# Eight gate projections: three 256-column passes per weight tile become a 512-column pass and a 256-column pass

### What is the reference?

```python
proj = h @ w_in            # h: 256 x 1024
..., g_mla, g_fox = jnp.split(proj, IN_OFFSETS, axis=-1)   # 1024 + 1024 columns
...
y = jax.nn.sigmoid(g_mla) * (o_mla @ w_o_mla) + jax.nn.sigmoid(g_fox) * (o_fox @ w_o_fox)
```

### Which lines change?

The gate chunks leave `rows` for a new function `wide_tiles`. Each tile of outputs takes a bank of its own. For each of 8 feature tiles, whi goes against the 512 columns of `HX[:, k]` (hi and lo), and wlo against the 256 columns of `Hh`, into the first half of the bank. ScalarE copies the second half (128 x 256) into `GA`, VectorE adds the first half to it, and that frees the bank. On VectorE both adds stand ahead of `after()` and `refill()`.

```diff
+    def wide_tiles(key, src, evac):
+
+        n = NUMBER[key]
+        ensure(n)
+        for nt in range(2):
+            b = bank()
+            emit("wide", n, src, b, nt)
+            if nt == 0:
+                middle()
+            else:
+                st["done"] = n
+            evac(n, b, nt)
+        after()
+        refill(n)
...
     for g in range(8):
-        rows(("in", 9 + g), "mix", evac=lambda n, b, pr, g=g: emit("ev_gate", n, b, g))
+        wide_tiles(("in", 9 + g), "mix", lambda n, b, nt, g=g: emit("ev_gate", n, b, nt, g))
...
-            elif step in ("ev_gate", "ev_vf", "ev_v"):
+            elif step in ("ev_vf", "ev_v"):
                 free[a[1]] = ("a_ev", (a[0], 0))
+            elif step == "ev_gate":
+                free[a[1]] = ("v_gate", (a[0], a[2]))
...
             elif step == "ev_gate":
-                n, b, g = a
-                on.wait_ge("t_mm", (n, 0))
-                e.activation(pair(GA, 2 * g), PS[:, b, :], ACT.Copy).then_inc(*up("a_ev", (n, 0)))
+                n, b, nt, g = a
+                on.wait_ge("t_mm", (n, nt))
+                e.activation(GA[:, 2 * g + nt, :], PS[:, b, T:2 * T], ACT.Copy).then_inc(*up("a_part", (n, nt)))
...
             elif step == "gates":
                 i, = a
-                on.wait_ge("a_ev", (NUMBER[("in", 16)], 0))
+                on.wait_ge("v_gate", (NUMBER[("in", 16)], 1))
...
+            elif step == "ev_gate":
+                n, b, nt, g = a
+                on.wait_ge("a_part", (n, nt))
+                e.tensor_tensor(GA[:, 2 * g + nt, :], PS[:, b, 0:T], GA[:, 2 * g + nt, :], ALU.add).then_inc(
+                    *up("v_gate", (n, nt)))
```

### What did one profiled run look like?

The page is one execution under the profiler, slowest core; times in us unless marked ns, Lnnn a source line. Parts: engine busy times, 40 slices in busy tenths (PEclk is TensorE's granted clock), DMA queues, the critical chain, the costliest instruction groups (busy, mean ns, idle before and its releaser), DMA issues.

```text
span 1006.4 us, 16631 instructions
## 1 busy us (share of the span) xinstructions
PE 996.4 (99%) x6640; PEld 894.9 (89%) x6640; DVE 719.6 (72%) x1224; ACT 600.0 (60%) x1011; POOL 0.4 (0%) x5
## 2 busy tenths in 40 slices
PE   8999999999999999999999999999999999999997
PEld 7899999998888888999999888888999899888886
DVE  4898888878888888887658665655766558565552
ACT  4678665647665656867647545554666546555453
POOL 0000000000000000000000000000000000000000
PEclk8999999999999999999999999999999999999999
DMA  9965668545556664563325556555553337555521
GB/s 365 366 241 204 243 230 299 197 164 192 201 197 247 214 246 168 210 209 127 126 88 220 201 203 204 172 181 202 217 189 134 126 105 252 199 178 177 203 81 42
DMA packets 28443, 196.72 MB, mean 195 GB/s; under 512 B 3152, under 2 KB 3664, under 8 KB 5584
## 3 DMA queue, kind: packets, MB, share of 16 engines
q1 hardware_dynamic: 28080, 195.14, 54.4%
q10 hardware_dynamic: 288, 0.52, 0.1%
HBM read 194.61 MB, written 1.05 MB: 194 GB/s over the span
## 4 chain that ended last, share of the span: by engine, by line
PE 96%; DVE 1%; ACT 1%; DMA 1%; issue 0%; ACTq 0%; SPq 0%
PE PS L1217 17%; PE PS L1220 9%; PE PS L1035 8%; PE PS L1308 8%; PE PS L1309 8%; PE PS L1310 8%; PE PS L1036 7%; PE PS L1037 7%; PE PS L1187 4%; PE PS L1190 3%; PE PS L1188 3%; PE PS L1250 2%; PE PS L1251 2%; PE PS L1252 2%; PE PS L1407 2%; PE PS L1396 1%
## 5 line engine op out<-in xcount | busy, mean ns | idle before, releaser
L1873 DVE TENSOR_TENSOR wlo<-raw,whi 128x1024 fp32r<-128x1024 f32 x306 | 358.3, 1216 | 60.4 <-ACT whi L1470 57.7
L1470 ACT ACTIVATE whi<-raw 128x1024 fp32r<-128x1024 f32 x300 | 297.9, 1047 | 59.3 <-PE PS L1310 53.5
L1217 PE MATMUL PS<-HX,whi 128*128 128x512 f32 x736 | 261.3, 398 | 0.0
L1220 PE MATMUL PS<-HX,wlo 128*128 128x256 f32 x736 | 206.6, 281 | 0.0
L1217 PEld LDWEIGHTS PS<-HX,whi 128*128 128x128 f32 x736 | 138.3, 188 | 33.9
L1035 PE MATMUL PS<-HX,whi 128*128 128x256 f32 x496 | 145.8, 294 | 0.0
L1036 PE MATMUL PS<-HX,whi 128*128 128x256 f32 x496 | 140.8, 284 | 0.0
L1037 PE MATMUL PS<-HX,wlo 128*128 128x256 f32 x496 | 140.7, 284 | 0.0
L1220 PEld LDWEIGHTS PS<-HX,wlo 128*128 128x128 f32 x736 | 139.0, 189 | 1.2
L1308 PE MATMUL PS<-whi,Oh 128*128 128x512 f32 x344 | 134.8, 392 | 0.0
L1309 PE MATMUL PS<-wlo,Oh 128*128 128x512 f32 x344 | 134.2, 390 | 0.0
(11 more groups left out here) (269 smaller groups left out, 1649.6 us busy)
## 6 DMA issues: line engine op xcount, KB each, us to landing
raw<-wall SPq DMA_DIRECT2D x151, 1024.0 KB, 5.0
raw<-wada SPq DMA_DIRECT2D x18, 1024.0 KB, 5.0
raw<-wall SPq DMA_DIRECT2D x8, 512.0 KB, 15.4
GA<-wada SPq DMA_DIRECT2D x2, 1024.0 KB, 18.8
GA<-alibi SPq DMA_DIRECT2D x1, 2048.0 KB, 9.4
raw<-wall SPq DMA_DIRECT2D x2, 768.0 KB, 5.3
X<-xt SPq DMA_DIRECT2D x1, 1024.0 KB, 6.4
KM<-wada SPq DMA_DIRECT2D x1, 1024.0 KB, 13.7
```

Source lines behind the costliest of these rows:

```text
L1217: e.matmul(PS[:, b, :], whi[place(n)][:, at:at + 128], HX[:, k, :, :].rearrange("p h t -> p (h t)"), start=k == 0, stop=k == 7, skip_group ...
L1220: m = e.matmul(PS[:, b, 0:T], wlo[place(n)][:, at:at + 128], Hh[:, k, :], start=False, stop=k == 7, skip_group_check=True)
L1470: e.activation(whi[place(n)][:, c], raw[i % RAW][:, c], ACT.Copy).then_inc(*up("a_whi", (n, half)))
L1873: e.tensor_tensor(wlo[place(n)][:, c], raw[i % RAW][:, c], f32(whi[place(n)][:, c]), ALU.subtract).then_inc(*up("v_wlo", (n, half)))
```

### How fast was the old version?

| what | value |
|---|---|
| measured time | 1005.75 us (1005.74 to 1005.75) |
| span of the profiled execution | 1006.4 us |
| busy over the span | PE 996.4, DVE 719.6, ACT 600.0 us |
| busy in 105 to 176 us (gate chunks, start of the o chunks) | PE 71.00, DVE 59.53, ACT 42.30 us; granted clock 1.00 |
| ScalarE starts to evict a gate chunk, at us | 109.46, 118.14, 127.76, 136.44, 145.12, 153.80, 162.11, 168.86 |
| VectorE starts the reciprocal of a head pair, at us | 108.57, 117.40, 127.34, 136.16, 144.99, 153.82 |
| last of its scaling, at us | 109.80, 118.62, 128.56, 137.39, 146.22, 155.04 |
| TensorE starts to transpose that head pair, at us | 113.11, 122.66, 131.41, 140.09, 148.70, 158.40 |

### Faster or slower?

Run time went up by 0.63%.

The changed kernel takes 1011.28 us (median) where the kernel before takes 1005.72 us; the ratio is 1.0063, with a 95% interval from 1.0051 to 1.0074 (it isn't quite the quotient of the medians, 1.0055). It is 5.56 us slower. One of the six executions of the changed kernel, left out of the ratio, took 1384.57 us with a granted clock of 0.65 on average; the other five took 1010.94 to 1013.55 us. The profiled executions differ by less, 1008.8 against 1006.4 us of span, since the one of before lost time ahead of the gates: TensorE's granted clock was 0.95 on average in its first 105 us and 0.98 in the changed kernel's. So the stretch with the change is measured here between two marks that both traces have: the first `values` matmul in the middle of gate chunk 0, and the last warm-up matmuls of the norm behind the mixer.

What follows compares the result with a forecast made beforehand. TensorE was taken to set the end, busy from 105 to 176 us. Its restart 6.1 us later, holding earlier stalls and swallowing the saving, was added to 1005.75 for about 1011.8 us, range 1008.3 to 1013.6 us.

Steps and rivals of the forecast that it cites:

- VectorE's lag: Among the gate chunks, VectorE's reciprocals come later than before, by 1.6 us in chunk 0 up to 6.85 in chunk 5.
- VectorE's only regular idle time: From 105 to 176 us VectorE never waits for TensorE and idles regularly only 1.38 us, for the exponentials.
- The growth of the lag: In each gate chunk, ScalarE's copy and two adds put VectorE's reciprocal about 1.05 us later.
- The restart behind that wait: At the ada transposes behind chunk 5, TensorE restarts at about 160.0 us, some 6.1 us later than today.
- The lag of 1.6 us for chunk 0: In gate chunk 0 the reciprocal comes 1.6 us later, as the second add awaits the chunk's end.
- The waits for scaled probabilities: At TensorE's transposes, a lead of 2.5 to 4 us is used up from chunk 3 on, costing 2 to 3.5 us.
- one wait for a bank: The ada transposes behind chunk 5 need the bank of that chunk's first tile, freed by VectorE's add, about 160.0 us.
- The saving of the passes: Over the gates' 128 triples, wide pairs in place of three 256-column passes save TensorE 0.5 to 0.8 us.
- the last wait: TensorE's 6.1 us later restart at the ada transposes behind chunk 5 holds the earlier stalls and swallows the saving.

### Why was the prediction right, and where its steps missed?

**The main cause.** The change made the kernel slower, by 5.56 us (1005.72 to 1011.28 us), because it gave sixteen adds of 0.42 us to a VectorE that already kept no more than pace with TensorE among the gate chunks. VectorE needed 8.83 us for a chunk's work, where TensorE needed 8.68, and needs 9.76 with the adds; TensorE, which sets the end, then waited 6.2 us for it in the 71 us from 105 to 176 us, where it had not waited at all. With the adds alone left out the kernel took 1004.82 us; with them kept and a part of VectorE's other work (three of eight accumulations of each ada block but the last) left out it took 1005.15 us; with the adds' place filled by an equal VectorE instruction over the old three passes it took 1012.68 us (in its profiled execution some 2.6 us of that were a lower clock of TensorE behind a wait).

**What was right.** The forecast of 1011.8 us came from following VectorE's lag chunk by chunk; its busy share of 84% alone doesn't show that it has no room. Three things held. VectorE's only regular idle time was the 1.38 us for ScalarE's exponentials, which an add that itself waits for ScalarE can't fill. The adds stood ahead of the reciprocal. And the ada transposes (of the sums that VectorE accumulates) behind chunk 5 needed a bank that an add of the same chunk frees; there TensorE waited longest, 3.21 us, and TensorE had no idle time that could take the delay back before the norm: from the middle of chunk 7 to the norm both kernels took 54.2 us.

**What missed.**
- The growth of the lag was forecast as 1.05 us per chunk and measured 0.93. The copy added 0.27 us to the idle time (1.65 against 1.38 us), not its full 0.38.
- The restart behind that wait was forecast at 160.0 us. Counted from the same matmul in the middle of chunk 0, which stood 3.40 us earlier in the changed kernel's trace, it came at 160.14 us (156.74 + 3.40). That it fits so well is luck in part, as three errors cancelled. The lag of chunk 0 was 1.92 us and not 1.6; its growth over the next five chunks was 4.59 us and not 5.25; and TensorE restarted 0.19 us ahead of VectorE's reciprocal (156.93) and not 0.7, 0.49 us behind the start of the adds at 156.25, which is about the length of the first one.
- The lag of 1.6 us for chunk 0 rested on the second add waiting for the chunk's end. In the changed kernel's trace it didn't wait: VectorE came into chunk 0 about 1 us further behind TensorE than before (its first maximum was ready 3.64 us behind the `values` matmul, and 2.66 before), while no add had run yet. With the ada sums in other banks, a kernel that is the same up to there, it came in at 2.71 us, the second add waited 0.51 us and the lag was 1.60 us, as forecast. Why the one profiled execution came in later stays open.
- The waits for scaled probabilities were forecast from chunk 3 on, at 2 to 3.5 us. They began in the middle of chunk 4 and were 0.38 and 0.98 us.
- The prediction named one wait for a bank, behind chunk 5. There is a second behind chunk 1, where the first ada sum stands in the same place: 1.66 us. A wait at one place shortens those behind it: with the ada sums in other banks this wait was gone, and those for the probabilities were 2.8 us in place of 1.4.
- The saving of the passes was mis-sized: 0.5 to 0.8 us, from a pair of 0.354 us in a later stage. Among the gates a pair took 0.354 us in some chunks and 0.346 in others, so that between chunks without a wait TensorE needs 0.11 or 0.20 us less. With the adds left out the way from the middle of chunk 0 to that of chunk 7 was 0.26 us shorter than before in spite of a wait of 0.90 us, so the passes saved about 1.2 us there. The forecast had the last wait swallow the whole saving, and most of it did vanish; but behind that restart the passes still gave some 0.4 us back, which is why a restart 6.1 us late made 5.75 us between the two marks.

**Why a cure at one place didn't help.** With the ada sums moved to two other banks the kernel took 1009.28 us: the 4.9 us of waits for banks were replaced by waits of 2.8 us for the scaling (1.4 in the changed kernel) and 1.1 us for the scores. With the scaling moved ahead of the adds it took 1011.63 us: the waits for the scaling went and those for banks grew from 4.9 to 5.3 us. Both leave VectorE behind, 9.75 and 9.49 us per chunk, and TensorE waits at whichever of its results it needs next. Whether a kernel with both of these and a VectorE freed of some work would gain wasn't tried.

### What carries over to other kernels?

Before giving work to a second engine, compare its cycle with that of the bounding engine chunk by chunk (the distance of the same instruction in neighbouring chunks), and count as room only idle time that the new instruction can fill: here 84% busy was already full. Then look for what that engine hands to the bounding one, banks first, and how far ahead each stands; the smallest lead, over the growth of the lag per chunk, says when the first wait comes. Giving each tile a bank of its own under the same number of banks shortens those leads (0.9 us of waiting was left here even without the adds), and a saving ahead of a wait for the other engine is lost in that wait.

### What did the runs show of the hardware?

- A wait of some microseconds can cost more than itself. With the three passes back TensorE waited 3.11 us, and with the scaling ahead of the adds 4.00 us. In both traces the granted clock fell from 1.00 during the wait or at its end (0.70 and 0.72 on average from 155 to 157 us, with the restart at 156.88 and 155.90) and was 0.50, its lower level of 1.2 GHz, behind it; a 256-column pass cost 0.21 us in place of 0.12, and the way to the next mark took 6.00 and 4.93 us, against 3.45 and 3.36 at full clock in the same executions. In the changed kernel's profiled execution the clock stayed at 1.00 behind a wait of 3.21 us, so the length of the wait alone doesn't tell. The Trainium skill ("TensorE: Matmul & The Clock Gate", "What's actually happening") says that the gate knows only half and full clock and follows how busy the array was. The windows that lie whole in a stretch agree with 0.50 and 1.00; the 0.70 and 0.72 are means over a change.
- Among the gate chunks of the changed kernel a pair of a 512- and a 256-column pass cost 0.354 us in some chunks (14 pairs from 103.33 us on) and 0.346 us in others (14 pairs from 123.20 us on), at a granted clock of 1.00 in both, while three passes of 256 columns stayed at 0.358 to 0.360. What sets the two values wasn't tried.
